# Keys before queries, branch A attention in pairs of heads, rotations in PSUM, value product by column halves

## What was changed

1. The block `kva` comes first, in the banks of `turn_ps`, `score_ps` and `out_ps`; queries (`qa`) are made second, unit by unit. Roots of all key heads are taken at once. Keys are rotated in their PSUM bank (`rotate_k`), between the parts of the first two query units; queries are rotated in theirs (`rotate_q`), and the bank is free only after that. Attention begins when all query tiles are rotated and `scale_q` is done. `turn_r` stands behind the fourth query unit.
2. `turn_q` turns one tile of queries (all heads) inside attention, a tick before its first unit, and splits it into `hi` and `lo` straight from PSUM. `q_split` is gone. Keys are kept as `k_hi` and `k_lo`, both key heads in one tile.
3. A pair of units is one head of either key head. Their scores are three products each, on partition halves 0 to 63 and 64 to 127, in alternation. Both units go through maxima and exponential in the pair's tick, here and in branch B. `probs` has four buffers, `probsT` three, `tok` two.
4. A step `divide` scales the probabilities by the reciprocal of their sum before they are turned.
5. The value product of a pair has the values as weights (64 columns for each half) and writes the output already turned, each head in its own half of the partitions. `turn_a` is gone; `split_a` splits the finished output into `hi` and `lo`. Rows of `w_a_out` are loaded as two pieces of 64, in the new order of heads.
6. Branch B's tiles are rotated in the PSUM bank as well; ScalarE copies channels 16 to 63 of each head.

```diff
-TOK_BUFS = 5
+TOK_BUFS = 2
+PT_BUFS = 3
+P_BUFS = 4
...
+            if 0 <= i - 1 < len(units) and units[i - 1][0] == "A":
+                steps.append(("divide", i - 1))
+            paired = i < len(units) and i % 2 == 0
+            early = paired and i and units[i - 1][0] != "A"
...
+            if paired:
+                steps.extend([("softmax", i), ("softmax", i + 1)])
             if 0 <= i - 3 < len(units):
                 steps.append(("pv", i - 3))
...
+    take_keys()
+    take_keys()
+    for t in range(TILES):
+        unit("qa", t, TILES, 3, between=take_keys)
+        if t == 3:
+            steps += [("turn_r", 0), ("turn_r", 1)]
+        take_keys()
+    assert not waiting
+    steps.append(("scale_q",))
...
             def scores_a(u):
+                if u == 0:
+                    pe.wait_ge(kva_free, TILES)
+                else:
+                    pe.wait_ge(expd, u)
...
+                for j in range(len(segs)):
+                    for product in range(3):
+                        for x in range(2):
+                            h, k0, nk = units[u + x][2][j]
+                            rows = slice(x * HD, (x + 1) * HD)
+                            q = (q_lo if product == 2 else q_hi)[rows, t % 2, h % A_GROUP, :]
+                            k = (k_lo if product == 1 else k_hi)[rows, k0 * P:(k0 + nk) * P]
+                            last = pe.matmul(score_ps[x][:, j * nk * P:(j + 1) * nk * P], q, k, start=(product == 0),
+                                             stop=(product == 2))
...
             def pv(u):
+                        for j in range(nk):
+                            for x in range(A_KV):
+                                last = pe.matmul(bank[x * HD:(x + 1) * HD, s * P:(s + 1) * P],
+                                                 v_a[:, k0 + j, x * HD:(x + 1) * HD],
+                                                 probsT[:, (u - 1 + x) % PT_BUFS, (s * nk + j) * P:(s * nk + j + 1) * P],
+                                                 start=(j == 0), stop=(j == nk - 1))
...
                 elif kind == "roots":
                     act.wait_ge(x_means, 1)
+                    for t in range(TILES):
+                        act.wait_ge(kva_done, t + 1)
+                        act.activation(k_sq[:, t, :], kva_banks[t][:, 0:P], ACT.Square).then_inc(k_squared, 1)
                     act.activation(x_rms[:, :], x_ms[:, :], ACT.Sqrt).then_inc(x_sqrt, 1)
+                    act.wait_ge(k_sums, 1)
+                    act.activation(k_rms[:, :], k_ssq[:, :], ACT.Sqrt, scale=1.0 / HD).then_inc(k_roots, 1)
...
+            def normalise(u):
+                dve.wait_ge(expd, u + 1)
+                link(dve.reciprocal(den[:, col:col + ns], den[:, col:col + ns]))
+                for s in range(ns):
+                    part = probs[:, u % P_BUFS, s * width:(s + 1) * width]
+                    last = dve.tensor_scalar(part, part, den[:, col + s:col + s + 1], None, ALU.mult)
+                last.then_inc(probs_scaled, 1)
```

More of the change, by code:

```diff
@@ L163, in prepare @@
             units.append(new)
-            steps.append(("q_split", len(units) - 1))
+            if new[2][0][0] == 0:
+                steps.append(("turn_q", new[1]))
     def attend(count=1):
@@ L175, in attend @@
                     fresh.remove(entry)
+            i = state["tick"]
             prepare()
@@ L191, in attend @@
                 steps.append(("turn_p", i - 2))
-            if paired and units[i - 1][0] == "A":
+            if paired and not early:
                 steps.append(("scores_pair", i))
-            if i < len(units):
-                steps.append(("scores", i))
+            if paired:
+                steps.extend([("softmax", i), ("softmax", i + 1)])
             if 0 <= i - 3 < len(units):
@@ L225, in make_schedule, with take_keys @@
     steps.append(("roots",))
[L227 to L240, removed]
+    keys_left = list(range(TILES))
+    def take_keys():
+        if keys_left:
+            t = keys_left.pop(0)
+            steps.append(("take_kva", t))
+            waiting.append(("kva", t))
+        if len(waiting) > 2 or (waiting and not keys_left):
             turn_next()
         attend(1)
+    take_keys()
[7 more added lines that the diff above has]
+    steps.append(("scale_q",))
+    state["scaled"] = True
     for name, rate in (("qk0", 3), ("v12", 3), ("qk1", 3), ("qk2", 3)):
@@ L254, in make_schedule @@
         attend(1)
-    left = iter(range(TILES))
+    left = iter(range(4))
     def attend_or_turn():
@@ L263, in attend_or_turn @@
             steps.append(("send_stats",))
-        t = next(left, None)
-        if t is not None:
-            steps.append(("turn_a", t))
+        c = next(left, None)
+        if c is not None:
+            steps.append(("split_a", c))
     for i in range(8):
@@ L337, in __init__, with out_groups @@
             self.landed.append(self.landed_total[n % RING])
+def out_groups(units):
+    group, n = [], -1
+    for u, (branch, _, _) in enumerate(units):
+        n += not (branch == "A" and u % 2)
+        group.append(n)
+    return group
 def stat_col(branch, t, h):
@@ L892, in _ @@
                     last.then_inc(turned, 1)
-                elif kind == "scores" and units[s[1]][0] == "A":
-                    scores_a(s[1])
                 elif kind == "scores_pair":
-                    scores_pair(s[1])
+                    (scores_a if units[s[1]][0] == "A" else scores_pair)(s[1])
                 elif kind == "turn_p":
@@ L942, in _ @@
             act.dma_start(g_col[:, :], g_turned).then_inc(gain_in, 16)
-            act.dma_start(ring_whole[:, 0, :], matrices["w_in"][0:P, Q_A:Q_A + COLS]).then_inc(landed[0], 16)
+            for matrix, row, col, width, at, part, rows in plan.chunks[0]:
+                act.dma_start(ring_whole[part:part + rows, 0, at:at + width],
+                              matrices[matrix][row:row + rows, col:col + width]).then_inc(landed[0], 16)
             act.wait_ge(dve_step, 1)
```

479 lines of the change are left out of this document (246 added, 233 removed).

## What the kernel has to compute

```
h = rmsnorm(x, g_mix);  z = h @ w_in          # 1024 x 5120: qa ka va qb kb vb ga gb
A: 8 query heads on 2 key/value heads; q, k = rmsnorm per head, then axial rotation;
   softmax(q k^T / 8) v over all tokens of the group           -> @ w_a_out
B: 12 heads in 3 groups of window and dilation (128/1, 512/4, 2048/16); rotation of the first
   16 channels of a head; softmax, groups combined by their denominators -> @ w_b_out
x = x + (sigmoid(ga) * ya + sigmoid(gb) * yb) @ w_out
x = x + square(relu(rmsnorm(x, g_mlp) @ w_up)) @ w_down;  y = rmsnorm(x, g_final)
```

## Where the time went without the edit

| | |
|---|---|
| median of three runs | 1194.35 us |
| the profiled execution | 1193.6 us |
| its span | 1191.8 us |
| mean granted clock of TensorE | 0.994 of 2.4 GHz |
| TensorE busy (6186 products) | 1153.5 us, 97% |
| weight loads busy | 1040.9 us, 87% |
| VectorE, ScalarE, GpSimd busy | 561.5, 414.8, 320.7 us |

### Profiler output for the unedited kernel

The page is one execution under the profiler, slowest core; times in us unless marked ns, Lnnn a source line. Parts: engine busy times, 40 slices in busy tenths (PEclk is TensorE's granted clock), DMA queues, the critical chain, the costliest instruction groups (busy, mean ns, idle before and its releaser), DMA issues.

```text
span 1191.8 us, 16489 instructions
## 1 busy us (share of the span) xinstructions
PE 1153.5 (97%) x6186; PEld 1040.9 (87%) x6186; DVE 561.5 (47%) x1007; ACT 414.8 (35%) x929; POOL 320.7 (27%) x244
## 2 busy tenths in 40 slices
PE   8898999989999999999999999999999999999997
PEld 6776898977889999999788989898898989898896
DVE  7576654555554342422615635344352625344354
ACT  7436666655455321221324312213130212212122
POOL 6311102020111150441713232415041332415120
PEclk9999999999999999999999999999999999999999
DMA  9301020200202030221522012222221112222202
GB/s 349 100 11 61 1 72 1 71 1 3 70 1 72 12 101 19 71 89 57 191 71 69 11 63 71 72 70 70 70 70 37 47 57 70 70 70 70 70 0 106
DMA packets 47125, 77.15 MB, mean 65 GB/s; under 512 B 7648, under 2 KB 18272, under 8 KB 47072
## 3 DMA queue, kind: packets, MB, share of 16 engines
q1 hardware_dynamic: 43488, 71.83, 18.2%
q10 hardware_dynamic: 3584, 4.61, 1.1%
HBM read 73.20 MB, written 3.22 MB: 64 GB/s over the span
## 4 chain that ended last, share of the span: by engine, by line
PE 87%; DVE 7%; issue 3%; ACT 2%; DMA 0%; ACTq 0%; DVEq 0%
PE unit_ps L691 18%; PE unit_ps L692 17%; PE unit_ps L693 17%; PE score_ps L691 7%; PE score_ps L692 7%; PE score_ps L693 7%; PE out_ps L824 4%; PE turn_ps L805 2%; DVE q_lo L1495 1%; PE score_ps L795 1%; PE unit_ps L752 1%; PE score_ps L752 1%; PE out_ps L752 1%; PE score_ps L770 1%; PE turn_ps L919 1%
## 5 line engine op out<-in xcount | busy, mean ns | idle before, releaser
L666 POOL TENSOR_TENSOR ring_lo<-ring_whole,ring_hi 128x512 fp32r<-128x512 f32 x236 | 311.9, 1343 | 832.9 <-ACT ring_hi L951 832.6
L691 PE MATMUL score_ps<-act_hi,ring_hi 128*128 128x384 f32 x512 | 171.3, 335 | 0.0
L693 PE MATMUL score_ps<-act_hi,ring_lo 128*128 128x384 f32 x512 | 171.1, 334 | 0.0
L692 PE MATMUL score_ps<-act_lo,ring_hi 128*128 128x384 f32 x512 | 171.1, 334 | 0.0
L961 ACT ACTIVATE relu<-score_ps 128x384 f32<-128x384 f32 x64 | 31.5, 493 | 380.2 <-PE score_ps L693 380.2
L951 ACT ACTIVATE ring_hi<-ring_whole 128x512 fp32r<-128x512 f32 x236 | 143.5, 625 | 42.0 <-DMA ring_whole<-in_w_up 22.5
L693 PE MATMUL unit_ps<-ring_hi,u_lo 128*128 128x512 f32 x384 | 151.3, 394 | 0.0
L691 PE MATMUL unit_ps<-ring_hi,u_hi 128*128 128x512 f32 x384 | 151.3, 394 | 0.0
L692 PE MATMUL unit_ps<-ring_lo,u_hi 128*128 128x512 f32 x384 | 151.3, 394 | 0.0
L1332 DVE TENSOR_TENSOR x<-x,unit_ps 128x512 f32<-128x512 f32 x96 | 65.8, 686 | 177.2 <-PE unit_ps L693 177.2
L691 PE MATMUL unit_ps<-ring_hi,act_hi 128*128 128x512 f32 x336 | 144.4, 430 | 1.3 <-DVE mix_part L1471 1.2
(11 more groups left out here) (174 smaller groups left out, 1797.2 us busy)
## 6 DMA issues: line engine op xcount, KB each, us to landing
ring_whole<-in_w_up SPq DMA_DIRECT2D x64, 256.0 KB, 4.6
ring_whole<-in_w_down SPq DMA_DIRECT2D x64, 256.0 KB, 4.4
ring_whole<-in_w_in SPq DMA_DIRECT2D x47, 256.0 KB, 4.7
ring_whole<-in_w_in SPq DMA_DIRECT2D x64, 128.0 KB, 2.9
ring_whole<-in_w_out SPq DMA_DIRECT2D x16, 256.0 KB, 4.1
xT<-in_x_turned SPq DMA_DIRECT2D x16, 192.0 KB, 4.7
x_in<-in_x_prompt SPq DMA_DIRECT2D x4, 512.0 KB, 6.8
ring_whole<-in_w_a_out SPq DMA_DIRECT2D x8, 256.0 KB, 4.7
```

The lines of the kernel that those rows point to most:

```text
L666: pool.tensor_tensor(ring_lo[:, slot, :], ring_whole[:, slot, :], ring_hi[:, slot, :].bitcast(F32), ALU.subtract).then_inc(lo_cut, 1)
L691: pe.matmul(out, sta[0], mov[0], start=first, stop=False)
L692: pe.matmul(out, sta[0], mov[1], start=False, stop=False)
L693: return pe.matmul(out, sta[1], mov[0], start=False, stop=last)
```

## On the chip

The edit saved 2.2% of the run time.

The changed kernel takes **1169.0 us** (median, 1166.8 to 1169.9), beside 1194.9 for the kernel before on the same chip: a ratio of 0.978, 95% interval 0.976 to 0.980. The profiled execution has a span of 1168.1 us, 23.7 less than before. That is faster, as forecast, and inside the case's own width of 1156 to 1172, but 4 us above the 1165 predicted.

What follows compares the result with a forecast made beforehand. TensorE, busy 97% of the span, was taken as the bound. Terms -18.4 - 2.6 + 1.6 - 0.6 - 4.7 - 6.5 + 2 = -29.2 us took 1193.6 (+0.75 to the median) to 1165 us, range 1156 to 1172.

Steps and rivals of the forecast that it cites:

- the case's own width: Whole kernel: the range 1156 to 1172 us around the forecast 1165, for waits, first stage, slow clock and form changes.
- rival of serial halves: Branch A pairs: column halves run serially, +18 us, 1183 (chance 0.17); fp32r row halves, +14, 1179 (0.12); both, 1197 (0.03).
- the loss of the early weight load: Slower rival, value product: each of 16 instructions takes its whole 0.275 us; +70 us, 1235; chance 0.05.
- The waits of the second stage: Keys and queries, before attention: TensorE waits of 4.1, 1.5 and 3.9 us, 9.5 together; the stage's net gain 0.6.
- Three changes between full, row and column form at 0.1 each: Branch A pair on TensorE: form changes cost 0.30 us of 2.68 per pair; 20 pairs gain 18.4 us.
- the 0.90 for the value product: Branch A pair: 16 column-half instructions run side by side, 8 pairs at 0.11 us; one after the other 1.79.
- The upper bound that stood beside my value: Branch A form changes: if TensorE empties itself, 0.16 us more each, sixty times, 3.6 us above the forecast.
- "Nothing" for the two DMAs of 128 KB: First stage: key-product chunks loaded as two DMAs instead of one of 256 KB cost nothing; product still ends at 40.4 us.
- 6.3 of waits and the slow clock behind one of them: Branch B: maxima done two ticks ahead remove 6.3 us of waits and 1.7 of slow clock; 1.5 left, -6.5.
- Waits of 7.2 us: Branch A after 95 us: waits, nearly all behind the query split, fall from 7.2 to 2.5 us; -4.7.
- the divisions to cost 2: Branch A: divisions with both sides in SBUF are slowed beside GpSimd's cuts, half of it reaching TensorE; +2 us.
- the VectorE rival: Branch A: VectorE sets the pace, rotations ahead of divisions in its queue; 0.4 us a pair, +8, 1173; chance 0.08.

Runs made afterwards that it cites:

- the ten traces: Ten traces of runs with the changed kernel's first stage, the changed kernel's own included; their second stage starts between 41.05 and 42.84 us, 41.9 on average.
- three such moves: Each alone on the changed kernel: divisions at the end of the softmax tick (1164.7 us), three keys waiting instead of two (1164.8), first query tile turned early (1163.5).
- three keys rotated ahead, alone: Changed kernel, but three keys instead of two wait before the first key transpose, which stands behind two query parts; 1164.8 us, ratio 0.976.
- the four edits together: Changed kernel with divisions early, three keys rotated ahead, first query tile turned early, and one first-chunk piece issued by SyncE; 1154.4 us, ratio 0.967.

## Review

### Why the prediction was right, and where its terms were off

**What went as forecast.** Halves run side by side in fp32r rows and in f32 columns; neither rival of serial halves happened, nor the loss of the early weight load (0.064 us per instruction, where 0.147 was the point from which it decides). The waits of the second stage came within 0.5 us of their forecast. `turn_a` is gone and nothing waits for `split_a`.

**The pair.** The step that failed is "Three changes between full, row and column form at 0.1 each", with the 0.90 for the value product beside it. A pair takes 3.00 us and not 2.68: 20 x 0.60 = 12 us gained instead of 18.4. The rows say where: the transposes ahead of the scores 0.53 (0.35 and a change), three score steps 0.90 in place of 0.69, the value product 1.02, the product behind it 0.34. One more change measured 0.16 us. The upper bound that stood beside my value, 3.6 us over all, was the right one; it explains half of the 6.4. The other 2.8 us are also steps at the start and end of the blocks, by the rows, but no run isolates them. The gain that remains is all in the value product, 2 x 0.81 to 1.02, and in the scores, 1.10 to 0.90; transposes and the exit give 0.2 back.

**The first stage.** "Nothing" for the two DMAs of 128 KB was wrong: the sum looked at SyncE's queue and the norms, not at ScalarE's, where chunk 0 is issued. The second piece lands late, the first product waits for both, and it starts 1.8 us later than before. The second stage started 2.4 us later in the profiled execution, 1.5 on the average of the ten traces; the difference is how long the half clock of the start lasted. The second stage itself was forecast at 54.3 us (94.7 - 40.4) and took 55.2: its waits were 0.7 us shorter than forecast, but half clock stood behind two of them, 10.2 us in all at a cost of up to 5.1, where the sum has 2.5.

**Branch B.** "6.3 of waits and the slow clock behind one of them" did go, all 8.0 us, where 6.5 was taken. The cause given, that both units of a pair are done two ticks ahead, is shown for a part only: undoing it brought 2.5 us of waits back, the rotations 2.3 more, and 3.2 came back in no run. So this term is nearly right as a number, and right as a mechanism for a third. The prediction had the row that tells of the rotations, 1.29 against 0.29 us for a pass with two SBUF operands beside a cut, and used it only against the new divisions.

**Divisions and branch A.** Waits of 7.2 us were to fall to 2.5 and the divisions to cost 2: 4.5 together, and the rows show 3.0 + 1.5 = 4.5. The split is not as thought. The divisions hold 3.0 of it, nearly all by their place behind a rotation and at most 0.5 by GpSimd. This is the VectorE rival in small: it was there in four ticks, not in each.

**The sum.** By the traces: +2.9 up to the end of the first `qk0` unit, -25.2 in attention (-12 pairs, -2.6 `turn_a`, +1.6 turns, -2.7 waits of A, -8.0 of B, -1.5 in pieces that no row separates), -1.4 behind it: -23.7, where -29.2 was forecast. The 6.4 of the pairs and the 3.5 of the two stages ahead of attention were partly paid back by 1.5 from branch B and 2.9 in pieces that no term of the forecast names. Part of the closeness of 1169 to 1165 is therefore luck: errors of 9.9 and 4.4 us with opposite signs.

### What to carry to other kernels

When blocks of another tile form are put between products, count each change of form at what an instruction lasts beyond its step (0.16 us here), and order the work so that there are few. Taking turns made no difference for blocks of three and three, and 0.49 us for eight and eight. Where an in-order engine stands idle in a wait while finished work is queued behind it, moving that work ahead is cheap: three such moves took 13.6 us here (9.8 in the second stage and 3.8 behind it), somewhat more than the 12 of the paired products, and gave 0.5 us back as another wait. And a wait costs more than its length where the granted clock halves behind it.

### What the runs showed of the hardware that was not expected

- An instruction of the other half starts ahead of queued ones: past two in row halves of three and three (full overlap), past three in column halves of eight and eight, where it did not start while four or more were waiting. Other lengths were not tried.
- A pass over 128x128 elements with both operands in SBUF took 1.02 to 1.27 us beside a cut of GpSimd and 0.29 alone; with one operand in PSUM it took 0.29 beside a cut as well. Moving one operand of one short step was worth 8.1 us of attention with the pairing of branch B undone, more than that pairing's 2.8.
- The same wait of 1.9 us ahead of the first key transpose had half clock behind it in one run (three keys rotated ahead, alone: granted clock 0.96 over the six query units) and none in another (the four edits together: 1.00). And behind the same wait of 4.0 us the half clock lasted 6.8 us in some runs and 3.4 in others that have the same edits up to there. What tells them apart was not settled.
